# Small parameters as rows, a weight load in 11 pieces, norms among the products, gates every sixth slot

**Profile.** The page is one execution under the profiler, slowest core; times in us unless marked ns, Lnnn a source line. Parts: engine busy times, 40 slices in busy tenths (PEclk is TensorE's granted clock), DMA queues, the critical chain, the costliest instruction groups (busy, mean ns, idle before and its releaser), DMA issues.

```text
span 2075.0 us, 33083 instructions; the slowest of 8 cores (2050.4 to 2075.0 us)
## 1 busy us (share of the span) xinstructions
PE 1806.1 (87%) x11902; PEld 963.6 (46%) x11902; DVE 784.8 (38%) x1853; ACT 626.0 (30%) x1266; POOL 195.1 (9%) x275
## 2 busy tenths in 40 slices
PE   7965989999987959988889886598899989999998
PEld 3432434555443434565677643143344434455555
DVE  4210231243125887743875431513342222122233
ACT  4110310211023222567678401516211130111122
POOL 3110100110003401110111000000001110011000
PEclk9987989999987979999899998599899989999999
DMA  7648812553033703794475407411327680144322
GB/s 158 112 53 96 111 27 81 67 77 42 1 42 127 106 3 121 163 187 71 62 104 73 174 20 132 72 21 21 41 33 105 78 121 1 21 62 64 49 82 92
DMA packets 196978, 159.40 MB, mean 77 GB/s; under 512 B 22624, under 2 KB 180480, under 8 KB 196292
## 3 DMA queue, kind: packets, MB, share of 16 engines
q0 software_dynamic: 152928, 92.01, 33.5%
q1 hardware_dynamic: 43892, 65.27, 11.1%
HBM read 210.64 MB, written 33.59 MB: 118 GB/s over the span
## 4 chain that ended last, share of the span: by engine, by line
PE 73%; DVE 10%; ACT 6%; issue 4%; DMA 4%; another core or an unknown queue 1%; DVEq 0%; SPq 0%; ACTq 0%; POOL 0%; POOLq 0%
PE pp L707 16%; PE pp L676 15%; PE pp L669 15%; PE pp L1817 6%; PE pp L935 3%; PE pp L2641 3%; PE pp L2230 2%; DVE s5xt L1331 2%; PE pp L2191 2%; PE pp L568 2%; ACT sq L542 2%; DMA wu<-w_ffn_gu 2%; PE pp L830 1%; DMA ktok<-ck 1%
## 5 line engine op out<-in xcount | busy, mean ns | idle before, releaser
L669 PE MATMUL pp<-xn,wg 128*128 128x512 bf16 (+1 forms) x1760 | 365.4, 349 | 37.8 <-DMA wg<-w_ffn_gu 33.4
L676 PE MATMUL pp<-xn,wu 128*128 128x512 bf16 (+1 forms) x1760 | 364.3, 350 | 12.3 <-DMA wu<-w_ffn_gu 12.3
L769 DVE TENSOR_TENSOR h<-pp,sg 128x512 bf16<-128x512 f32 (+1 forms) x220 | 134.6, 612 | 533.0 <-PE pp L676 507.1
L707 PE MATMUL pp<-h,wd 128*128 128x512 bf16 (+1 forms) x1760 | 330.5, 350 | 3.8 <-DVE hT L789 2.0
L727 ACT ACTIVATE sg<-pp 128x512 bf16<-128x512 f32 (+1 forms) x220 | 117.4, 533 | 541.8 <-PE pp L669 534.2
L669 PEld LDWEIGHTS pp<-xn,wg 128*128 128x128 bf16 x1760 | 159.7, 98 | 207.6 <-issue 47.6
L676 PEld LDWEIGHTS pp<-xn,wu 128*128 128x128 bf16 x1760 | 160.2, 98 | 182.2 <-issue 19.6
L707 PEld LDWEIGHTS pp<-h,wd 128*128 128x128 bf16 x1760 | 158.3, 98 | 170.8 <-issue 9.9
L2290 ACT ACTIVATE P<-pp 128x512 bf16<-128x512 f32 (+1 forms) x352 | 183.0, 586 | 68.0 <-PE pp L2191 34.7
L789 DVE SCALAR_TENSOR_TENSOR hT<-pp,hT 128x512 f32<-128x512 f32 (+1 forms) x80 | 48.5, 610 | 230.6 <-PE pp L707 230.6
L542 ACT ACTIVATE sq<-hT 128x512 bf16<-128x512 f32 (+1 forms) x160 | 81.2, 557 | 137.9 <-DVE hT L789 87.2
(11 more groups left out here) (312 smaller groups left out, 1867.1 us busy)
## 6 DMA issues: line engine op xcount, KB each, us to landing
wg<-w_ffn_gu POOLq DMA_DIRECT2D x44, 512.0 KB, 6.1
wu<-w_ffn_gu POOLq DMA_DIRECT2D x44, 512.0 KB, 8.0
wd<-w_ffn_d POOLq DMA_DIRECT2D x4, 2816.0 KB, 25.9
hT<-hsc SPq DMA_DIRECT2D x4, 2176.0 KB, 19.6
xstg<-xp SPq DMA_DIRECT2D x16, 512.0 KB, 5.6
ktok<-ck POOLq DMA_DIRECT2D x16, 512.0 KB, 9.1
vtc<-cv POOLq DMA_DIRECT2D x16, 512.0 KB, 6.5
yp<-yst SPq DMA_DIRECT2D x16, 512.0 KB, 2.6
```

Source lines behind the costliest of these rows:

```text
L669: m = e.matmul(pg[:, 0:w], lhsT=gv[:, kc, j * 128:(j + 1) * 128], rhs=self.fm(self.xn, kc, c0 - s0, c1 - s0, nc_), start=kc == 0, stop=kc ...
L676: m = e.matmul(pu[:, 0:w], lhsT=uv[:, kc, j * 128:(j + 1) * 128], rhs=self.fm(self.xn, kc, c0 - s0, c1 - s0, nc_), start=kc == 0, stop=kc ...
L707: m = e.matmul(pt[:, 0:w], lhsT=wv[:, hc, o * 128:(o + 1) * 128], rhs=self.fm(self.h1, hc, c0 - s0, c1 - s0, nc_), start=hc == 0, stop=hc ...
L769: e.tensor_tensor(out=self.fm(self.h1, hc, c0 - s0, c1 - s0, s1 - s0), in0=self.ps[2 * r + 1][:, 0:w], in1=self.sg[r][:, 0:w], op=ALU.mult ...
```

**Old kernel.**

- median of three runs: 2081.32 us
- the profiled execution: 2076.61 us
- span of its slowest core (5): 2075.0 us
- spans of the other cores (0 to 4, 6, 7): 2052.1, 2059.8, 2050.4, 2061.1, 2062.6, 2066.6, 2063.0 us
- busy on core 5: TensorE, VectorE, ScalarE, GpSimd: 1806.1, 784.8, 626.0, 195.1 us
- DMA: 196978 packets, of them 22624 under 512 bytes

**Task.**

```python
h = x + 0.5 * swiglu(rmsnorm(x, g_ffn1), w_ffn1_gu, w_ffn1_d)
u, q, k, v = split(rmsnorm(h, g_mix) @ w_in)
y_ssm = s5(u)   # a_bar = exp(lambda*dt), scan, + ssm_d*u, gelu,
                # then y * sigmoid(y @ w_glu + b_glu)   <- "the gates"
y_att = diff_attention(q, k, v)   # weight: exp(lq0.lk0) - exp(lq1.lk1) + 0.2
h = h + concat(y_ssm, y_att) @ w_out
h = h + cross_attention(rmsnorm(h), memory)
y = rmsnorm(h + 0.5 * swiglu(rmsnorm(h, g_ffn2), w_ffn2_gu, w_ffn2_d), g_final)
```

**Change tried.** Four edits. The small parameters that came as columns or in strides now come as rows: `ssm_log_dt` whole to each of 128 partitions, `ssm_d` in runs of 16 values to 32 partitions, `b_glu` and the two lambda vectors as rows beside the others; TensorE's turn at pair 33 covers 70 rows and waits for nine loads, VectorE copies the columns out, and the lambda product moves from pair 33 to pair 38. `wd[0]` is loaded in 11 pieces of two slices (256 KB each), one behind each hp from 2 to 9 and three behind hp 10. The norms of part 1 stand behind groups 2, 6 and 10 of part 0's downs on TensorE, and behind groups 4, 8 and 12 on VectorE. The gate multiplications stand at every sixth slot, 96 to 282.

```diff
     def sync_program(self, e):
-        self.sp_load_x(e, 2, 11)
-        self.sp_attn(e)
-        self.sp_load_x(e, 11, 17)
+        self.sp_load_x(e, 2, 17)
         self.sp_s5_small(e)
...
     def pool_ffn(self, e, f):
-                if hp == (5 if f == 1 else 1) and si == 0:
+                if hp >= 2 and si == 0:
                     if f == 2:
                         G["p_mm"].wait_ge(e, (3, 7, 4))
                     else:
                         G["x_tr"].wait_ge(e, (4, 1))
-                    e.dma_start(out=self.wd[0][:, :].rearrange("p (h n) -> p h n", n=512),
-                                in_=wdv[:, :, 0:512]).then_inc(G["d_wdA"].sem, G["d_wdA"].up(f))
+                    g = G["d_wdA"]
+                    for c in (hp - 2,) if hp < 10 else (8, 9, 10):
+                        e.dma_start(out=self.wd[0][:, c * 1024:(c + 1) * 1024].rearrange("p (h n) -> p h n", n=512),
+                                    in_=wdv[:, 2 * c:2 * c + 2, 0:512]).then_inc(g.sem, g.up((f, c)))
+                    g.count[f] = g.n
...
     def pe_ffn(self, e, f):
                     if n == 33:
                         self.pe_s5_params(e)
+                    if n == 38:
                         self.pe_lambda(e)
-            if si == 0:
-                for (b, c0, c1) in self.ffn_blocks(1):
-                    self.pe_norm(e, ("f", f, b), c1 - c0)
...
                 m.then_inc(G["f_down"].sem, G["f_down"].up((f, si, half, b, oc)))
+                if si == 0 and n in (2, 6, 10):
+                    nb, n0, n1 = self.ffn_blocks(1)[n // 4]
+                    self.pe_norm(e, ("f", f, nb), n1 - n0)
...
-    def dve_ffn_norm(self, e, f, si):
+    def dve_ffn_norm(self, e, f, n):
+        if n in (4, 8, 12):
+            s0, s1 = SBS[1]
+            b, c0, c1 = self.ffn_blocks(1)[n // 4 - 1]
             self.dve_norm(e, ("f", f, b), "g_ffn%d" % f, lambda kc: self.h(kc, c0, c1),
...
     def sp_s5_small(self, e):
-        for gs in range(2):
-            src = bass.AP(tensor=W["ssm_log_dt"].tensor, offset=gs, ap=[[0, 64], [2, 16]])
...
-        for t in range(8):
-            e.dma_start(out=self.dcolB[16 * t:16 * t + 16, :],
-                        in_=W["ssm_d"].rearrange("(g h) -> h g", h=16), allow_slow_non_contiguous=True).then_inc(g.sem, g.up(t))
-        e.dma_start(out=self.bglu[:, 0:4], in_=W["b_glu"].rearrange("(k p) -> p k", p=128),
-                    allow_slow_non_contiguous=True).then_inc(G["d_bglu"].sem, G["d_bglu"].up(0))
+        src = bass.AP(tensor=W["ssm_log_dt"].tensor, offset=0, ap=[[0, 128], [1, 32]])
+        e.dma_start(out=self.dtraw[:, :], in_=src).then_inc(g.sem, g.up(4))
+        src = bass.AP(tensor=W["ssm_d"].tensor, offset=0, ap=[[16, 32], [0, 8], [1, 16]])
+        e.dma_start(out=self.prm[32:64, 0:128].rearrange("p (t c) -> p t c", c=16), in_=src).then_inc(g.sem, g.up(5))
+        e.dma_start(out=self.prm[64:68, 0:128], in_=W["b_glu"].rearrange("(k p) -> k p", p=128)).then_inc(g.sem, g.up(6))
+        for i, nm in enumerate(("lambda_q", "lambda_k")):
+            e.dma_start(out=self.prm[68 + i:69 + i, 0:128], in_=W[nm].rearrange("(o p) -> o p", o=1)).then_inc(g.sem, g.up(7 + i))
...
     def dve_attn(self, e):
-            if n > glu and gate < 32 and n % 3 == 0:
+            if n > glu and gate < 32 and n % 6 == 0:
                 self.dve_s5_glu(e, gate)
```

More of the change, by code:

```diff
@@ L72 @@
 ENGINE_SIGNALS = [
-    "const_pool", "const_dve", "const_one",
+    "const_pool", "const_dve",
     "x_tr", "x_put_dve", "x_put_act",
@@ L1114, in pe_s5_params @@
         G = self.G
-        G["d_prm"].wait_ge(e, 5)
+        G["d_prm"].wait_ge(e, 8)
         G["const_dve"].wait_ge(e, "gains")
-        for j in range(3):
-            t = e.transpose(self.ps[6][:, j * 32:(j + 1) * 32], self.prm[0:32, j * 128:(j + 1) * 128], self.idf[0:32, 0:32])
-        t.then_inc(G["s_tr"].sem, G["s_tr"].up("prm"))
+        G["x_put_act"].wait_ge(e, 16)
+        G["x_put_dve"].wait_ge(e, 16)
+        for j in range(1, 3):
+            e.transpose(self.ps[6][:, j * 32:(j + 1) * 32], self.prm[0:32, j * 128:(j + 1) * 128], self.idf[0:32, 0:32])
+        e.transpose(self.ps[4][:, 0:70], self.prm[0:70, 0:128], self.idf[0:70, 0:70]).then_inc(G["s_tr"].sem, G["s_tr"].up("prm"))
     def act_s5_small(self, e, n):
@@ L1124, in act_s5_small @@
         if n == 35:
+            G["d_prm"].wait_ge(e, 8)
+            for gs in range(2):
+                x = e.activation(out=self.S("dt")[64 * gs:64 * gs + 64, :], in_=self.raw(self.dtraw, 64 * gs, 64, gs, [[2, 16]]), func=AF.Exp)
+            x.then_inc(G["s_a"].sem, G["s_a"].up("dt"))
+        if n == 41:
             self.act_lambda(e)
-            G["d_prm"].wait_ge(e, 5)
-            e.activation(out=self.S("dt"), in_=self.S("dt"), func=AF.Exp).then_inc(G["s_a"].sem, G["s_a"].up("dt"))
         if n == 62:
@@ L1164, in dve_s5_small @@
         pt = self.ps[6]
-        e.tensor_copy(out=S("ar"), in_=pt[:, 0:16])
-        e.tensor_copy(out=S("ai"), in_=pt[:, 16:32])
+        pr = self.ps[4]
+        e.tensor_copy(out=self.dcolB[:, :], in_=pr[:, 32:64])
+        e.tensor_copy(out=self.bglu[:, 0:4], in_=pr[:, 64:68])
+        done(e.tensor_copy(out=self.lam[:, 0:2], in_=pr[:, 68:70]))
+        e.tensor_copy(out=S("ar"), in_=pr[:, 0:16])
+        done(e.tensor_copy(out=S("ai"), in_=pr[:, 16:32]))
+        self.dve_lambda(e)
         e.tensor_copy(out=self.sh0[:, 0:32], in_=pt[:, 32:64])
@@ L1738, in act_s5_glu @@
         G = self.G
-        G["d_bglu"].wait_ge(e, 0)
+        G["s_v"].wait_ge(e, "small")
         G["s_ymm"].wait_ge(e, 31)
@@ L2058, in var_k @@
         return self.vb[h % 2][:, o:o + 128]
-    def sp_attn(self, e):
-        G, W, lt = self.G, self.W, self.lam
-        g = G["d_lam"]
-        G["const_one"].wait_ge(e, "lam")
-        for i, (col, nm) in enumerate(((0, "lambda_q"), (1, "lambda_k"))):
-            e.dma_start(out=lt[:, col:col + 1], in_=W[nm].rearrange("(p o) -> p o", o=1), allow_slow_non_contiguous=True
-                        ).then_inc(g.sem, g.up(i))
     def dve_lam(self, e):
```

19 lines of the change are left out of this document (6 added, 13 removed).

**Outcome.** Run time went down by 2.7%.

The change makes the kernel faster: 0.9728 of the time before, 95% interval 0.9687 to 0.9770. That is some 57 us less; 47 were forecast, at 2034 us.

A forecast was written before the change was run, and what follows sets the result against it. TensorE's order of work, with its waits for late gate and up tiles, was taken as the bound. 2075.0 - 33.1 - 7 - 5 = 2029.9 us of span, plus 1.6 around it and half of 4.7, gave 2034 us; eight-in-ten range 2018 to 2054.

The forecast's parts named there:

- Small parameters and pieces: First half step, part 0: removing TensorE's waits for gate and up tiles shortens the slowest core by 33.1 us.
- what differs is that SyncE's eight loads of ssm_d (and two of ssm_log_dt) are under way: First half step: these small strided loads make tiles late; ssm_d's and ssm_log_dt's took a median 21.4 us each.
- Price 0 for the rows as such: Small-parameter row loads, wanted at pair 33: landing hidden by products, extra turning and copies free; at worst 2 us.
- The tight place: Start of the first half step, with frames loading: hp 3's up tile lands after 15.9 us, wanted after about 20.
- The comparison with the second half step: There down loads landed after a median 23.2 us, with gate tiles beside them after 5.9 us, on the same queue.
- Norms: Both half steps: norms moved among part 0's downs shorten the pause before them; 7 us, bounds 0 and 14.5.
- Gates: Attention stage: gate multiplications at every sixth slot instead of every third save 5 us, bounds -3 and 15.
- nearer to the linear end: Attention stage: gates save only 5 of 15 us, since short blocks at a head's start crowd VectorE in any case.
- The last pieces share the queue: Rival: last three pieces and second half's load land together, downs start 10 us late in both half steps; 2054 us, chance 0.10.
- The delay is the memory's: Rival: memory at that time, not small or large loads, delays tiles; 33.1 us stay, 2067 us, chance 0.04.
- Crowding: Rival: tiles and piece outgrow a 13.9 us turn, nine turns late in both half steps; 2084 us, chance 0.04.
- The rows are no lighter: Rival: row loads weigh as much as columns; 390 runs instead of 6912 leave at most 3 us, inside the range.

The follow-up runs named there:

- e10: Changed kernel with ssm_d loaded again in its eight strided loads behind the rows, and used; 0.9689 of the time before, median 2025.97 us.
- e12: Changed kernel with ssm_log_dt alone loaded as before, in two strided loads; 0.9858 of the time before, median 2045.68 us.
- e1: Kernel before with only the small parameters loaded as rows; 0.9848 of the time before, median 2054.81 us.
- e9: Changed kernel with the down weights in one load again; 0.9726 of the time before, median 2035.08 us.
- e6: Changed kernel with the gate multiplications at every third slot again; 0.9742 of the time before, median 2033.49 us.
- e5: Kernel before with only the gate multiplications moved to every sixth slot; 0.9952 of the time before, median 2078.10 us.
- e7: Changed kernel with gates at every fourth slot, only in the long blocks of heads 1 and 2; 0.9708 of the time before, median 2026.81 us.
- e8: Changed kernel with each norm's eight TensorE products in four pairs between groups of part 0's downs; 0.9604 of the time before, median 2005.22 us.

**Why the prediction was right, and where it was off.**

**Small parameters and pieces** (33.1 us of the slowest core's span). The sum came out: 50.6 us of span, less 11.5 for the norms and 5.7 for the gates, leaves 33.4 for the stall. That is a remainder, on a slowest core that was 5 before and 4 after; the mean core's part is measured, 28.5 us. It was right to take the slowest core's gain from core 6 and not core 5's 45.3 us; that the term came within 0.3 us of the remainder is luck, as the slowest core and its wait change from one execution to the next. The reason was wrong in part. The step "what differs is that SyncE's eight loads of ssm_d (and two of ssm_log_dt) are under way" put the cause on the wrong member of the pair: e10 has ssm_d's eight without a stall, e12 has ssm_log_dt's two with it. The count of packets under 512 bytes, the number that carried the step, didn't tell the two apart, and 21.4 us to landing was what these loads suffered, not what they did. The forecast was saved by both being removed in one edit. Price 0 for the rows as such was right: no wait of the changed kernel names them.

**Pieces, the queue's arithmetic.** A piece landing "within about 15 us" was 10.4 us. Behind 100 us no gate or up tile was waited for, and the down weights nowhere. The tight place that the prediction names, among the frame loads, showed nothing either: the waits between 40 and 100 us are 2.8 us a core on average, as before. The comparison with the second half step was good as far as it went, but it hid a cost: a down load behind hp 1 was harmless there, and the prediction gave no price of its own to the same load behind hp 5 in the first half step, though the pieces were one of the two edits that its 33.1 us cover. e1 and e9 put it at 9.9 and 9.5 us of A.

**Norms** (7 us). The steps are: pause 18.7 and 18.3 us to 1.1, norms 12.2, lower clock 3.9 per half step. Measured: D loses 17.6 us (forecast 17.2), and in A, where the stall covers it, the pause falls from 18.7 us on core 5 to 1.3 on core 4, 17.4 (forecast 17.6); the norms take 11.6, and the lower clock 89.8 - 76.0 - 11.6 = 2.2 us. So the mis-sized term is that of the clock, 3.9 where 2.2 was measured, with 0.6 for the norms' own length; twice (1.7 + 0.6) is 4.6 us, and the norms gave about 2 x 17.6 - 11.9 - 11.8 = 11.5 us. The 1.3 us behind each of three norms was taken from the earlier trace rows, where ten products took 3.44 us; on core 4 it is 1.6 behind the first norm, nothing behind the second and 25.43 - 110 x 0.216 = 1.7 behind the third.

**Gates** (5 us). Measured 5.7 between before and after, 6.5 to e6 and 7.2 in e5. Inside the bounds, and near. But the reason for lying "nearer to the linear end" is not borne out (e7), and what decides is the count by slots: the 93 slots that lose every second gate get 10.5 us shorter and the 93 that receive them 4.2 us longer, 6.3 us in all. With every third slot the gates cost some 14.7 us, near the prediction's 15. It had no mechanism between its two ends, nothing gained and all of it, and that the point it chose there lies near is luck in part.

**Sum.** 2029.9 us of span were 2024.4: 5.5 us less, of which the norms explain 4.5 and the gates 0.7. The other step to the median, adding half of 4.7 us, went the wrong way: the profiled run took 2026.25 us and the other 2020.99. With two runs it isn't shown that this is because the varying delay is gone.

**Rivals.** *The last pieces share the queue*: no wait for the down weights, B starts 1.3 us behind the last up product. *The delay is the memory's*: fell, since e1 takes most of the stall away, and e12 brings it back with nothing changed but two small loads. *Crowding*: no turn behind 100 us was late, and those before it no later than in the kernel before. *The rows are no lighter*: they are lighter, but not by the number of runs, since e10's 5031 short packets cost nothing.

**What to carry to other kernels.**

When a stretch of slow DMA coincides with a crowd of small loads, don't blame the most numerous or the one with the longest landing: put each back alone, and look at which queue entries were issued ahead of those that suffer. A large load needed late belongs behind each turn's tiles in pieces, however well one large load fills the engines. And helper products that wait for another engine should stand one or two at a time between groups of the main product, where their operands are ready and TensorE never pauses: in e8 that gave 20 us in the two stages beyond moving them in one piece.

**What the runs showed of the hardware.**

- Two loads of 4 KB from SyncE's queue, 2048 runs of four bytes out of the same 128 bytes, came with a core at 7 to 48 GB/s for some 40 us, its DMA engines busy for three tenths of the time or less and 50 short packets passing in a microsecond (e12, core 7, the worst of eight); the issue of a harmless load behind them took 10.49 us instead of 0.46. Eight loads of 2 KB, 4096 runs of four bytes out of 2 KB, landed in a median of 6.7 us with the core at 105 GB/s, at up to 356 short packets a microsecond (e10, core 5).
- GpSimd's product of 128 x 272 bf16 takes 1500 ns, VectorE's 1329. While GpSimd ran, VectorE's operations with two SBUF inputs took up to 2.6 times as long (776 against 293 ns), and one with an input in PSUM was unchanged.
- TensorE's granted clock was 1.00 over 100 us with products of another accumulation put in between by pairs (e8), and 0.97 where the same products stood in three blocks with waits of 0.35 to 0.66 us inside them (after).
